# Two constant-vector product chunks of layer 1 moved behind layer 0's output projection, expert gathers moved behind stores, last sums by tile, last output in halves

## The chip, the cores and the metric

One core of one Trainium2 chip runs the kernel. The metric is the time of one execution on the device in microseconds (us); the number for the kernel before is the median of three runs.

## What is computed

Two layers of a backbone with 128 prompt tokens and 256 latent tokens, model width 1024. In each layer a normalized input is multiplied by w_in and goes through three kinds of attention, the branches are merged and multiplied by w_out, and a mixture of 16 experts follows. Each of the layer's norms and residual sums is modulated by six sections of a vector that comes from the conditioning vector alone:

```python
def _modulation(cond, ada_w, ada_b):
    m = jax.nn.silu(cond) @ ada_w + ada_b
    return jnp.split(m, 6, axis=-1)
...
def _latent_layer(x, mod, p, ...):
    sh1, sc1, g1, sh2, sc2, g2 = mod
    h = _rms(x, p["norm1_g"]) * (1 + sc1) + sh1
...
    x = x + g1 * _merge_branches(o_na, o_swa, o_ret, ga, gs, gre, p)
    h2 = _rms(x, p["norm2_g"]) * (1 + sc2) + sh2
    return x + g2 * _hier_moe(h2, p)
```

Section 1 is sc1, the scale of a layer's first norm; section 0 is its shift; section 5 is g2. After both layers the tokens are normalized once more and written out, with the caches and the state.

## The kernel before, in words

The 384 tokens are three tiles of 128 rows (t0 is the prompt, t1 and t2 the latents). Every weight chunk passes through shared memory slots: four ring slots (ring), four more for expert weights (in arena and biasT), three for the start. SyncE (SP) alone issues these loads, in one list in the order in which their slots fall free; each load first waits on chunk_done until TensorE has used the chunk that lay in its slot, and a load that waits holds all that stand behind it. The names of chunks are (kind, layer, ...): ada is a 256-column quarter of a section of the modulation (1 MB, 8 matmuls), z and g are w_in, br and out are four chunks each of the branch matrices and of w_out, gate, up and down are an expert's three matrices.

TensorE's order after the attention of layer l is: the four br chunks (L1158); in layer 0 only, ada(1,1,2) and ada(1,1,3) (L762); the four out chunks (L1176), which in layer 0 hold the row sums (mod_sums, L776) and the transposes (mod_columns, L785) of layer 1's scale; ada(l,5,0) and ada(l,5,1); two constant products without a use (keep_clock, L837); the transposes for the second norm (L847); the router (L1200 and on); ada(l,5,2..3) and ada(l+1,0,·); then the experts. Weights of z, br and out are split in fp32 high and low parts by ScalarE (w_hi, L625, L627) and VectorE (w_lo, L634, L637), one quarter of a chunk at a time, before TensorE can use them; L2555 on ScalarE splits the merged branches and marks the end of br.

In iteration e the experts' loop multiplies expert e by gate and up (L1259), turns the inputs of expert e+1 (inputs_turned, L1249) and multiplies expert e-1 by down (L1313). The tokens of an expert are a block of 96 rows. GpSimd (POOL) gathers a block's rows (load_block, L2818) into one of four buffers and stores the rows that come out (L2841); both are indirect transfers on POOL's own DMA queue, and POOL issues them in program order. Block 0 comes through a product on chip, blocks 1 to 15 through gathers. Store b waits until VectorE has written the output of block b; gather b waits on xgT_psum until the block that lay in its buffer has been turned. VectorE's batch L2150 makes the low parts of the down matrix's operand for the next product.

At the end of a layer POOL gathers each token's two expert rows (L2861, six gathers) and VectorE adds them: two adds into x for t0 (L2241), one add of the pair for t1 and t2 (L2247); then it adds what TensorE has summed in PSUM, in halves of 512 columns (half_summed, L2254), and x_ready tells that a tile is done. At the very end ScalarE takes squares (L2339), POOL takes roots (L2685, L2686), VectorE multiplies (L2287), and three transfers write the tiles.

## Time and profile before

| what | value |
|---|---|
| median of 3 runs | 1148.36 us (1146.9 to 1148.57) |
| profiled execution, own time | 1150.64 us |
| its span in the trace | 1148.7 us |
| mean granted TensorE clock | 0.988 of full speed |
| TensorE (PE) busy | 1074.0 us, 93% |
| VectorE (DVE) busy | 677.6 us, 59% |
| ScalarE (ACT) busy | 437.0 us, 38% |
| GpSimd (POOL) busy | 195.3 us, 17% |
| DMA | 267.03 MB, mean 232 GB/s |

All times below come from the one profiled execution and are counted from the start of its span. "Idle, released by" names the instruction that ended a wait. A DMA's landing is counted from its issue.

### The profile page before, as it was taken

The numbers are of one execution on the slowest core, as the hardware profiler recorded it, in microseconds if no ns is written. First come the engines' busy times: TensorE is split into PE (matmuls) and PEld (weight loads), VectorE is DVE, ScalarE is ACT, GpSimd is POOL, SyncE is SP. The second block draws the span as 40 slices with busy tenths as digits, with TensorE's granted clock in tenths as the row PEclk, the third lists the DMA queues.
The fourth block names the chain that finished last, engine by engine and source line by source line (L and its number), as shares of the span: only waits on it lengthen the run. The fifth ranks groups of instructions, "written<-read, shape, count | busy, mean of one in ns | idle before, by whom it ended". The sixth has DMA issues, their size and how long they took to land.

```text
span 1148.7 us, 23634 instructions
## 1 busy us (share of the span) xinstructions
PE 1074.0 (93%) x9841; PEld 891.5 (78%) x9841; DVE 677.6 (59%) x1465; ACT 437.0 (38%) x940; POOL 195.3 (17%) x232
## 2 busy tenths in 40 slices
PE   4999999999998999999989999999999998999994
PEld 2677778889996678878857677788999886888782
DVE  3534555655475557767683336655455857686676
ACT  4343245543433423333342233565234433332331
POOL 0021160001021131221121112300010301432103
PEclk9999999999999999999999999999999999999998
DMA  9989999222457589999756998611243367899965
GB/s 322 353 220 231 243 296 334 76 69 84 141 190 280 184 303 345 381 367 368 289 185 201 243 240 244 175 54 58 79 128 128 118 249 262 301 357 371 374 269 184
DMA packets 136751, 267.03 MB, mean 232 GB/s; under 512 B 9990, under 2 KB 92086, under 8 KB 128448
## 3 DMA queue, kind: packets, MB, share of 16 engines
q1 hardware_dynamic: 119280, 220.18, 55.9%
q0 software_dynamic: 16608, 43.13, 13.5%
q10 hardware_dynamic: 752, 2.15, 0.5%
q8 instruction: 81, 1.33, 0.5%
q14 instruction: 30, 0.25, 0.1%
HBM read 249.76 MB, written 26.76 MB: 241 GB/s over the span
## 4 chain that ended last, share of the span: by engine, by line
PE 70%; DMA 16%; DVE 7%; ACT 3%; issue 2%; POOL 1%; SPq 0%; DVEq 0%; POOLq 0%; ACTq 0%
PE ps L1035 17%; PE ps L830 16%; PE ps L1259 8%; PE ps L1158 6%; DMA biasT<-in_w_down 6%; PE ps L1313 4%; PE ps L1176 4%; DMA arena<-in_w_down 4%; PE ps L762 3%; DMA ring<-in_w_in 2%; PE ps L979 2%; PE ps L1019 2%; PE ps L1001 2%; DMA ring<-in_w_out 1%; DMA arena<-in_ada_w 1%
## 5 line engine op out<-in xcount | busy, mean ns | idle before, releaser
L637 DVE TENSOR_TENSOR w_lo<-ring,w_hi 128x512 fp32r<-128x512 f32 x128 | 87.6, 690 | 141.1 <-ACT w_hi L627 141.1
L627 ACT ACTIVATE w_hi<-ring 128x512 fp32r<-128x512 f32 x128 | 80.0, 630 | 205.9 <-PE ps L830 139.8
L634 DVE TENSOR_TENSOR w_lo<-ring,w_hi 128x512 fp32r<-128x512 f32 x128 | 88.4, 692 | 106.9 <-ACT w_hi L625 106.9
L1035 PE MATMUL ps<-h_hi,w_hi 128*128 128x384 f32 x384 | 134.5, 350 | 4.7 <-ACT arena L2497 4.7
L625 ACT ACTIVATE w_hi<-ring 128x512 fp32r<-128x512 f32 x128 | 80.3, 629 | 144.6 <-PE ps L1035 104.4
L1035 PE MATMUL ps<-h_lo,w_hi 128*128 128x384 f32 x384 | 129.3, 337 | 0.0
L1035 PE MATMUL ps<-h_hi,w_lo 128*128 128x384 f32 x384 | 129.2, 336 | 0.0
L830 PE MATMUL ps<-w_hi,h_hi 128*128 128x512 f32 x288 | 116.3, 404 | 7.1 <-DVE w_lo L637 3.9
L830 PE MATMUL ps<-w_lo,h_hi 128*128 128x512 f32 x288 | 113.2, 393 | 0.0
L830 PE MATMUL ps<-w_hi,h_lo 128*128 128x512 f32 x288 | 112.9, 392 | 0.0
L1259 PEld LDWEIGHTS ps<-arena,ring 128*64 128x64 f32 x1920 | 80.1, 137 | 5.7 <-issue 5.7
L1259 PE MATMUL ps<-arena,ring 128*64 128x96 f32 x1920 | 83.6, 247 | 0.1
L1035 PEld LDWEIGHTS ps<-h_hi,w_hi 128*128 128x128 f32 x384 | 72.7, 189 | 8.8 <-ACT arena L2497 6.4
L830 PEld LDWEIGHTS ps<-w_hi,h_hi 128*128 128x128 f32 x288 | 54.3, 189 | 29.4 <-issue 16.3
L1035 PEld LDWEIGHTS ps<-h_lo,w_hi 128*128 128x128 f32 x384 | 72.7, 189 | 0.0
L1035 PEld LDWEIGHTS ps<-h_hi,w_lo 128*128 128x128 f32 x384 | 72.5, 189 | 0.0
L830 PEld LDWEIGHTS ps<-w_hi,h_lo 128*128 128x128 f32 x288 | 54.5, 189 | 12.0
L830 PEld LDWEIGHTS ps<-w_lo,h_hi 128*128 128x128 f32 x288 | 54.5, 189 | 10.5
L2841 POOL DMA_INDIRECT scratch_ys<-arena,row_i x28 | 33.4, 1193 | 147.6 <-DVE arena L2131 144.3
L2150 DVE TENSOR_TENSOR h_lo<-ring,h_hi 128x512 fp32r<-128x512 f32 x64 | 40.0, 686 | 30.0 <-ACT h_hi L2617 30.0
L2617 ACT ACTIVATE h_hi<-ring 128x512 fp32r<-128x512 f32 x64 | 35.0, 619 | 59.3 <-DMA ring<-in_w_down 59.3
L1313 PE MATMUL ps<-h_hi,w_hi 128*96 128x512 f32 x120 | 49.1, 409 | 7.4 <-DVE h_lo L2150 7.4
(354 smaller groups left out, 2153.5 us busy)
## 6 DMA issues: line engine op xcount, KB each, us to landing
ring<-in_w_in SPq DMA_DIRECT2D x48, 1024.0 KB, 6.6
ring<-in_ada_w SPq DMA_DIRECT2D x38, 1024.0 KB, 10.0
ring<-in_w_down SPq DMA_DIRECT2D x18, 1024.0 KB, 17.8
ring<-in_w_up SPq DMA_DIRECT2D x16, 1024.0 KB, 18.0
ring<-in_w_gate SPq DMA_DIRECT2D x14, 1024.0 KB, 19.1
arena<-in_w_gate SPq DMA_DIRECT2D x10, 1024.0 KB, 16.6
ring<-in_w_out SPq DMA_DIRECT2D x8, 1024.0 KB, 5.1
arena<-in_w_up SPq DMA_DIRECT2D x8, 1024.0 KB, 17.1
```

What stands on the lines that cost most here:

```text
L625: eng.activation(gate_weights(w_hi, q), ring[:, slot, k0:k0 + 4, j * P:(j + 1) * P], ACT.Copy).then_inc(whi_ready, 1)
L627: eng.activation(w_hi[:, q % 2], ring[:, slot, 2 * q:2 * q + 2, :], ACT.Copy).then_inc(whi_ready, 1)
L634: eng.tensor_tensor(gate_weights(w_lo, q), ring[:, SLOT[seg, l, c], k0:k0 + 4, j * P:(j + 1) * P], gate_weights(w_hi, q).bitcast(F32), ALU ...
L637: eng.tensor_tensor(w_lo[:, q % 2], ring[:, SLOT[seg, l, c], 2 * q:2 * q + 2, :], w_hi[:, q % 2].bitcast(F32), ALU.subtract).then_inc(wlo_ ...
L830: mm = pe.matmul(ps[:, b + t, :], hx[:, k, t * P:(t + 1) * P], wx[:, q % 2].rearrange("p k c -> p (k c)"), start=(k == 0 and n == 0), stop ...
L1035: mm = pe.matmul(ps[:, bank, 0:TOK], gate_weights(wx, q)[:, kk, :], hx[:, k, :], start=(k == 0 and n == 0), stop=(k == KT - 1 and n == 2))
L1158: mm = pe.matmul(ps[:, bank, 0:TOK], gate_weights(wx, q)[:, kk, :], ox[:, k, :], start=(first and n == 0), stop=(last and n == 2))
L1176: mm = pe.matmul(ps[:, 3 * (s // 2) + t, :], zx[:, k, t * P:(t + 1) * P], wx[:, q % 2].rearrange("p k c -> p (k c)"), start=(k == 0 and n ...
L1259: mm = pe.matmul(ps[at:at + HD, bank, (2 * part + j) * CAP:(2 * part + j + 1) * CAP], w[:, k, j * P + at:j * P + at + HD], hgT[:, par, k, ...
L1313: mm = pe.matmul(ps[0:CAP, 4 + 2 * (e % 2) + half, :], a_piece(ax, e % 2)[:, j * CAP:(j + 1) * CAP], down_piece(wx, i), start=(j == 0 and ...
L2150: dve.tensor_tensor(down_piece(h_lo, i), down_source(l, e, q), down_piece(h_hi, i).bitcast(F32), ALU.subtract).then_inc(down_lo, 1)
L2617: act.activation(down_piece(h_hi, i), down_source(l, e, q), ACT.Copy).then_inc(down_hi, 1)
```

## The change

Five things change.

1. Layer 0 only: the chunks ada(1,1,2) and ada(1,1,3) are loaded and multiplied after ada(0,5,1), in the place of keep_clock, and no longer between br and out. So the four out chunks take the slots that br frees.
2. The sums, transposes and columns of layer 1's scale (mod_sums, mod_columns and VectorE's part) move from the out chunks of layer 0 to the experts' iteration e = 3, as those of the shift stand at e = 1. Their rows lie in kd meanwhile, copied by ScalarE before the router.
3. The last sums of both layers: rows of t0 and the pair of t1 come first, then both halves of t0 and of t1, then pair and halves of t2.
4. The last tile's final multiplication and its transfer are made in two halves.
5. Gather b+4 stands behind store b; before, gather b+6 stood ahead of store b (and gathers 4 and 5 ahead of all stores).

```diff
-        order += early[0:2] + [("br", l, s) for s in range(4)] + early[2:4] + [("out", l, s) for s in range(4)]
-        order += [("ada", l, 5, c) for c in range(4)]
+        order += early[0:2] + [("br", l, s) for s in range(4)] + [("out", l, s) for s in range(4)]
+        order += [("ada", l, 5, c) for c in (0, 1)] + early[2:4] + [("ada", l, 5, c) for c in (2, 3)]
...
-                if l + 1 < DEPTH:
-                    ada_chunk(l + 1, 1, 2)
-                    ada_chunk(l + 1, 1, 3)
...
-                        if l + 1 < DEPTH and (s, q) == (2, 1):
-                            mod_sums(l + 1, 1)
-                        if l + 1 < DEPTH and (s, q) == (3, 0):
-                            mod_columns(l + 1, 1)
...
-                keep_clock(6, 2)
+                if l + 1 < DEPTH:
+                    ada_chunk(l + 1, 1, 2)
+                    ada_chunk(l + 1, 1, 3)
+                else:
+                    keep_clock(6, 2)
                 norm_transposes(l, 1)
+                if l + 1 < DEPTH:
+                    pe.wait_ge(moved_row, MOVED_ROW[l + 1, 1])
...
-                    if e == 1 and l + 1 < DEPTH:
-                        mod_sums(l + 1, 0)
+                    if e in (1, 3) and l + 1 < DEPTH:
+                        if e == 3:
+                            pe.wait_ge(y_second, blocks(l, 1) + 2)
+                        mod_sums(l + 1, e // 2)
...
+                rows_summed(0)
+                rows_summed(1)
+                linked()
+                for t in range(TILES):
+                    if t == TILES - 1:
+                        rows_summed(t)
+                        linked()
+                    link(half_summed(t, 0))
+                    half_summed(t, 1).then_inc(x_ready, 1)
...
+                for c0, c1 in ((0, D),) if t < TILES - 1 else ((0, D // 2), (D // 2, D)):
+                    dve.scalar_tensor_tensor(out=xn[:, t, c0:c1], in0=x[:, t, c0:c1], scalar=rstd[:, t:t + 1], in1=fing[:, c0:c1],
+                                             op0=ALU.mult, op1=ALU.mult).then_inc(fin_ready, 1)
...
-                load_block(4)
...
-                pool.wait_ge(xgT_psum, l * N_EXP + 2)
-                load_block(5)
                 for b in range(STORED):
-                    if b + 6 < N_EXP:
-                        pool.wait_ge(xgT_psum, l * N_EXP + b + 3)
-                        load_block(b + 6)
                     pool.wait_ge(y_first, l * N_EXP + b + 2)
                     pool.wait_ge(y_second, l * N_EXP + b + 2)
                     pool.indirect_dma_start(a["ys"], ...)
+                    if b + 4 < N_EXP:
+                        pool.wait_ge(xgT_psum, l * N_EXP + b + 1)
+                        load_block(b + 4)
```

On SyncE, the loads from the end of layer 0's br chunks to its first expert stood so (in_ada_w x2 are the two chunks of layer 1's scale, of the x8 behind the second in_w_out the first four are ada(0,5,·)):

```order
L700 DMA ring<-in_ada_w 128x8x256 [waits chunk_done] x2
L697 DMA ring<-in_w_out 128x4x512 [waits chunk_done] x2
L700 DMA arena<-in_w_gate 128x2048 [waits zT_ready,br_read,chunk_done]
L700 DMA arena<-in_w_up 128x2048
L700 DMA biasT<-in_w_gate 128x2048 [waits chunk_done]
L700 DMA biasT<-in_w_up 128x2048 [waits chunk_done]
L697 DMA ring<-in_w_out 128x4x512 [waits chunk_done] x2
L700 DMA ring<-in_ada_w 128x8x256 [waits chunk_done] x8
```

After the change the same stretch of SyncE reads:

```order
L707 DMA ring<-in_w_out 128x4x512 [waits chunk_done] x4
L710 DMA arena<-in_w_gate 128x2048 [waits zT_ready,br_read,chunk_done]
L710 DMA arena<-in_w_up 128x2048
L710 DMA biasT<-in_w_gate 128x2048 [waits chunk_done]
L710 DMA biasT<-in_w_up 128x2048 [waits chunk_done]
L710 DMA ring<-in_ada_w 128x8x256 [waits chunk_done] x10
```

The third and fourth out chunk no longer stand behind the four expert loads, and the two ada loads stand behind these, where each waits for an out chunk to be used.

On POOL, the first gathers and stores of the experts (arena<-scratch_xs is a gather, scratch_ys<-arena a store) stood so before:

```order
L2818 DMA arena<-scratch_xs,token_i 96x1024 [waits xgT_psum,rows_ready]
L2818 DMA arena<-scratch_xs,token_i 96x1024 [waits xgT_psum]
L2841 DMA scratch_ys<-arena,row_i 2304x1024 [waits y_second,y_first]
L2818 DMA arena<-scratch_xs,token_i 96x1024 [waits xgT_psum]
L2841 DMA scratch_ys<-arena,row_i 2304x1024 [waits y_second,y_first]
```

After the change the same place of POOL reads:

```order
L2839 DMA scratch_ys<-arena,row_i 2304x1024 [waits y_second,y_first,rows_ready]
L2822 DMA arena<-scratch_xs,token_i 96x1024 [waits xgT_psum]
L2839 DMA scratch_ys<-arena,row_i 2304x1024 [waits y_second,y_first]
L2822 DMA arena<-scratch_xs,token_i 96x1024 [waits xgT_psum]
L2839 DMA scratch_ys<-arena,row_i 2304x1024 [waits y_second,y_first]
```

The gather that stood ahead of a store is a block further on than the one that now stands behind it, and it now waits in the queue for what the store waits for.

On VectorE, the last sums of layer 1 (x<-x,arena and arena<-arena are the gathered rows, x<-...,ps the halves) stood so before:

```order
L2247 TENSOR_TENSOR arena<-arena 128x1024 [waits yg_loaded3,yg_loaded2]
L2247 TENSOR_TENSOR arena<-arena 128x1024 [waits yg_loaded5,yg_loaded4]
L2254 TENSOR_TENSOR x<-x,ps 128x512 [waits summed,dve_chain]
L2254 TENSOR_TENSOR x<-arena,ps 128x512 [waits summed] x2
L2254 TENSOR_TENSOR x<-x,ps 128x512 [waits summed]
L2254 TENSOR_TENSOR x<-arena,ps 128x512 [waits summed] x2
```

After the change, on VectorE at the same place:

```order
L2256 TENSOR_TENSOR arena<-arena 128x1024 [waits yg_loaded3,yg_loaded2]
L2263 TENSOR_TENSOR x<-x,ps 128x512 [waits summed,dve_chain]
L2263 TENSOR_TENSOR x<-x,ps 128x512 [waits summed]
L2263 TENSOR_TENSOR x<-arena,ps 128x512 [waits summed] x2
L2256 TENSOR_TENSOR arena<-arena 128x1024 [waits yg_loaded5,yg_loaded4]
L2263 TENSOR_TENSOR x<-arena,ps 128x512 [waits summed,dve_chain]
```

The pair of t2, with its wait for the last two gathers, moved behind the halves of t0 and t1.

## Rows read from the trace of the kernel before

**Rows 1.** The page: busy time by engine, and GB/s in 40 slices.

```profile
PE 1074.0 (93%) x9841; PEld 891.5 (78%) x9841; DVE 677.6 (59%) x1465; ACT 437.0 (38%) x940; POOL 195.3 (17%) x232
...
GB/s 322 353 220 231 243 296 334 76 69 84 141 190 280 184 303 345 381 367 368 289 185 201 243 240 244 175 54 58 79 128 128 118 249 262 301 357 371 374 269 184
```

**Rows 2.** Chain of waits, 340 to 400 us: start, length, what.

```profile
356.30 14.33 DMA ring<-in_w_out
...
378.78 0.57 PE ps L776 x8
```

**Rows 3.** Groups on TensorE, 366 to 378 us: busy, mean ns, idle, its releaser.

```profile
L1176 PE MATMUL ps<-w_hi,h_hi 128*128 128x512 f32 x9 | 4.6, 511 | 4.3 <-DVE w_lo L637 4.3
```

**Rows 4.** Stretches: length, engines' busy us, granted clock, DMA share, GB/s.

```profile
370.00:377.00 7.00, 4.84 (x12) 3.81 (x13) 3.19 (x5) 1.78 (x3) 0.00 (x0) 0.52 1.09 356
377.00:392.00 15.00, 15.00 (x72) 11.54 (x70) 7.75 (x14) 5.00 (x12) 0.19 (x1) 1.00 0.25 80
```

**Rows 5.** Lines L2555, L762 (both layers) and L847: ns, first and last start.

```profile
L2555 ACT ACTIVATE h_hi<-work x4: 506/510/528, 349.0 to 350.8; 128x384 fp32r<-128x384 f32 x4
...
L2555 ACT ACTIVATE h_hi<-work x4: 507/512/525, 911.8 to 913.6; 128x384 fp32r<-128x384 f32 x4
...
L762 PE MATMUL ps<-ring,cond x32: 379/379/403, 392.0 to 393.6; 128*32 128x256 f32 x32
...
L762 PE MATMUL ps<-ring,cond x32: 379/379/403, 947.2 to 948.7; 128*32 128x256 f32 x32
...
L847 PE MATMUL ps<-cst,work x24: 272/273/299, 396.6 to 399.2; 128*128 128x128 f32 x24
```

**Rows 6.** Ring loads on SyncE issued from 383.0 to 392.6 us, two ada chunks:

```profile
DMA to landing us min/median/max: 5.3/5.6/5.9
```

**Rows 7.** Stretches at layer 1's start, columns as in rows 4.

```profile
595.00:599.00 4.00, 0.95 (x5) 0.78 (x5) 3.25 (x7) 3.50 (x7) 0.00 (x0) 0.99 0.00 0
599.00:602.40 3.40, 3.40 (x10) 2.62 (x9) 2.48 (x4) 1.77 (x3) 0.00 (x0) 0.51 0.00 0
```

**Rows 8.** Experts by line: turnings (987 to 1043 us), stores of layers 0 and 1, layer 1's landings.

```profile
L1249 PEld LDWEIGHTS ps<-cst,arena x56: 138/140/144, 987.9 to 1042.9; 96*128 96x128 f32 x56
...
L2841 POOL DMA_INDIRECT scratch_ys<-arena,row_i x14: 911/934/1112, 442.1 to 566.0; - x14
...
L2841 POOL DMA_INDIRECT scratch_ys<-arena,row_i x14: 911/933/3517, 993.6 to 1115.7; - x14
...
DMA to landing us min/median/max: 3.6/8.2/11.1
```

**Rows 9.** One store of layer 1, and VectorE's batch beside it.

```profile
L2841 POOL DMA_INDIRECT scratch_ys<-arena,row_i x1: 3502/3502/3502, 1011.6 to 1011.6; - x1
...
L2150 DVE TENSOR_TENSOR h_lo<-ring,h_hi x4: 679/681/683, 1011.8 to 1013.6; 128x512 fp32r<-128x512 f32 x4
```

**Rows 10.** Layer 0's first four gathers, back to back on POOL, and their landings.

```profile
L2818 POOL DMA_INDIRECT arena<-scratch_xs,token_i x4: 957/966/1076, 419.9 to 423.8; - x4
...
DMA to landing us min/median/max: 8.4/12.2/15.9
```

**Rows 11.** Last sums of layer 0 by line, and the idle time ahead of L2254.

```profile
L2247 DVE TENSOR_TENSOR arena<-arena x2: 1218/1219/1220, 584.4 to 586.9; 128x1024 f32<-128x1024 f32 x2
...
L2254 DVE TENSOR_TENSOR x<-x,ps x2: 686/688/689, 582.5 to 583.8; 128x512 f32<-128x512 f32 x2
...
  PE ps L1366: 2.5, 2
```

**Rows 12.** Chain of waits, 1118 to 1149 us.

```profile
1126.51 6.54 DMA arena<-scratch_ys,slot_i
...
1141.18 1.28 POOL msq L2685
```

**Rows 13.** Lines L2339 and L2287 at the end: ns, first and last start.

```profile
L2339 ACT ACTIVATE work<-x x3: 1040/1042/1057, 1136.9 to 1139.0; 128x1024 f32<-128x1024 f32 x3
...
L2287 DVE SCALAR_TENSOR_TENSOR work<-x,rstd,biasT x3: 1284/1285/1285, 1139.1 to 1143.1; 128x1024 f32<-128x1024 f32 x3
```

More of the change, by code:

```diff
@@ L547, in build, with summed_rows @@
                 ADA_ROW[item[1:3]] = 2 * (len(ADA_ROW) + 1)
-        MODS = [("pair", p) for p in range(4)] + [(0, 2), (0, 3), (0, 4), (1, 1), (1, 0), (1, 2), (1, 3), (1, 4)]
+        MODS = [("pair", p) for p in range(4)] + [(0, 2), (0, 3), (0, 4), (1, 0), (1, 1), (1, 2), (1, 3), (1, 4)]
         TURNED = [one for one in MODS if one[1] != 2 or one[0] == "pair"]
         MROW = {0: 0, 1: 0, 2: 0, 3: 1, 4: 0, 5: 1}
+        def summed_rows(l, sec):
+            return kcT[:, 0:2, :].rearrange("p n c -> p (n c)") if (l, sec) == (1, 0) else mod_rows
         def modulated(l, which):
@@ L585, in part_turned, with rows @@
             return ps[:, 2 + k // 2, k % 2 * 256:k % 2 * 256 + 256]
+        def rows(l, sec, c0, c1):
+            if (l, sec) == (1, 1):
+                return kd[:, :, :].rearrange("p n c -> p (n c)")[:, c0:c1]
+            return mrow[:, row_of(l, sec) + c0:row_of(l, sec) + c1]
         def row_of(l, sec):
@@ L730, in _ @@
             sp.wait_ge(fin_ready, 3)
-            sp.dma_start(out["y_sample"][0][P:2 * P, :], xn[:, 2, :]).then_inc(x_loaded, 16)
-            sp.wait_ge(x_loaded, 80)
+            sp.dma_start(out["y_sample"][0][P:2 * P, 0:D // 2], xn[:, 2, 0:D // 2]).then_inc(x_loaded, 16)
+            sp.wait_ge(fin_ready, 4)
+            sp.dma_start(out["y_sample"][0][P:2 * P, D // 2:D], xn[:, 2, D // 2:D]).then_inc(x_loaded, 16)
+            sp.wait_ge(x_loaded, 96)
         @block.tensor
@@ L752, in ada_chunk @@
                 elif moved(l, sec) and c % 2 == 0:
[L753 removed]
+                    if (l, sec, c) in ((0, 5, 0), (1, 1, 2)):
+                        pe.wait_ge(moved_row, 1)
+                    elif sec != 1:
                         pe.wait_ge(moved_row, MOVED_ROW[l, sec] - 2 + c // 2)
[L755 to L756 removed]
                 elif c % 2 == 0:
@@ L776, in mod_sums @@
                     mm = pe.matmul(ps[32 * j:32 * j + 32, 7, 0:256], group32[:, :],
-                                   mrow[:, row_of(l, sec) + 256 * j:row_of(l, sec) + 256 * (j + 1)],
+                                   rows(l, sec, 256 * j, 256 * (j + 1)),
                                    start=True, stop=True, tile_position=(0, 32 * j))
@@ L1351, in _ @@
                     down(e - 1)
-                    if e == 1 and l + 1 < DEPTH:
-                        mod_columns(l + 1, 0)
+                    if e in (1, 3) and l + 1 < DEPTH:
+                        mod_columns(l + 1, e // 2)
                 def onto_itself(t, half):
@@ L1952, in _ @@
                             x_update(q // 2)
-                    if s == 2 and l + 1 < DEPTH:
-                        mod_row_copy(l + 1, 1)
-                if l + 1 < DEPTH:
-                    modulation(l + 1, 1)
                 for t in range(TILES):
@@ L2196, in _ @@
                     activation_low(e)
-                    if e == 1 and l + 1 < DEPTH:
-                        mod_row_copy(l + 1, 0)
+                    if e in (1, 3) and l + 1 < DEPTH:
+                        mod_row_copy(l + 1, e // 2)
                     output_copied(e - 1)
-                    if e == 1 and l + 1 < DEPTH:
-                        modulation(l + 1, 0)
+                    if e in (1, 3) and l + 1 < DEPTH:
+                        modulation(l + 1, e // 2)
                     if e == 3:
@@ L2254, in half_summed, with rows_summed @@
                     return dve.tensor_tensor(x[:, t, cols], other, ps[:, 2 * t + half, :], ALU.add)
[L2256 to L2280 removed]
+                def rows_summed(t):
+                    if t in IN_PRODUCTS[l]:
+                        pair_summed(t)
+                    else:
+                        link(row_added(t, 0))
+                        link(row_added(t, 1))
+                rows_summed(0)
[7 more added lines that the diff above has]
+                    half_summed(t, 1).then_inc(x_ready, 1)
+                linked()
+                if l + 1 < DEPTH:
+                    first_low_quarters(l + 1)
                 dve.wait_ge(x_ready, l * XR + XR + 1)
@@ L2352, in moved_rows @@
                     done(("ada", ll, sec, 2 * half + 1))
-                    at = row_of(ll, sec) + half * 512
-                    act.activation(mrow[:, at:at + 512], ps[:, ada_bank(ll, sec, half), :], ACT.Copy).then_inc(moved_row, 1)
+                    act.activation(rows(ll, sec, half * 512, (half + 1) * 512), ps[:, ada_bank(ll, sec, half), :], ACT.Copy).then_inc(moved_row, 1)
                 if l:
@@ L2560, in _ @@
                         hi_quarter(act, l, "out", s, q)
-                    if s == 1 and l + 1 < DEPTH:
-                        moved_rows(l + 1, 1, 1)
                 act.wait_ge(x_half, l * 2 + 2)
@@ L2571, in _ @@
                 moved_rows(l, 5, 0)
+                if l + 1 < DEPTH:
+                    moved_rows(l + 1, 1, 1)
                 norm(1)
```

36 lines of the change are left out of this document (4 added, 32 removed).

## The prediction, made before the changed kernel ran

> **What bounds the kernel now.** I read the page first, for the busy shares: TensorE is busy for 1074.0 us, 93% of the span [rows 1], so time can be won only where it stands idle, runs at a low clock, or where the end of the program hangs on others. Then I read the chain of waits and the groups around each of the five edits.
>
> The chain finds the largest hole in layer 0's out chunks. A w_out load is on it for 14.33 us from its issue at 356.30 us [rows 2]: it is the first of two that stand on SyncE behind four expert loads. TensorE is idle for 4.3 us until that chunk is split [rows 3], and right after, from 370 to 377 us, the granted clock is 0.52, the lower of its two levels, 1.2 GHz [rows 4]; the matmuls of that stretch take 511 ns on the mean [rows 3]. In the experts TensorE has no hole while transfers keep up: seven blocks are turned from 987.9 to 1042.9 us, so one takes at most 55.0 / 6 = 9.2 us [rows 8]; the later time is that of the last of a block's eight transposes, and I take 9.1. By the stores the mean is (566.0 − 442.1) / 13 = 9.53 us in layer 0 and (1115.7 − 993.6) / 13 = 9.39 in layer 1 [rows 8]; the rest is waiting for weights, where the page shows 345 to 381 GB/s [rows 1]. The end hangs on the last gathers, then on VectorE, ScalarE and POOL in turn [rows 12, 13].
>
> **Parts 1 and 2, layer 0 from br to the norm.** Layer 1 already runs as layer 0 now will: out straight behind br, nothing inside. From the first split of the merged branches to ada(l,5,0) it takes 947.2 − 911.8 = 35.4 us, layer 0 takes 392.0 − 349.0 = 43.0 [rows 5]. The difference, 7.6 us, holds the stall, the slow stretch behind it, the two ada chunks and the scale's sums. I take all of it: ada(0,5,0) starts at 384.4. What could keep the stall is a late landing of the out loads; but they no longer stand behind the expert loads, and layer 1's order has no such hole. If only the 4.3 us of the stall went, the gain would be 4.3; that is the lower bound.
>
> Then a new wait. ada(1,1,3) takes the slot of the last out chunk, so its load is issued only when that chunk is done, about when ada(0,5,0) starts, at 384.5. Two such loads, with little else under way, landed 5.3 and 5.9 us after issue [rows 6]; I take 5.9: 390.4. Its eight matmuls then take half of what two chunks take, which is 393.6 + 0.4 − 392.0 = 2.0 [rows 5], so 1.0. Behind them in TensorE's queue stand the norm's transposes, now at about 391.5; they stood at 396.6 [rows 5]. The gain there is 5.1 us of the 7.6; with the lower landing it is 5.7, without a wait 7.6.
>
> In that wait TensorE has nothing: ada(0,5) and ada(1,1,2) end at 384.4 + 3.0 = 387.4, so it idles for about 3 us, where the constant products stood before. At layer 1's start it works for 0.95 of 4.00 us, and the granted clock is then 0.51 for 3.40 us [rows 7]. Half speed for 3.4 us of full work would cost 1.7 us; transposes and router are broken by waits for the other engines, so I take 0.8 (bounds 0 and 1.7). This part nets 5.1 − 0.8 = 4.3 us.
>
> Do the transfers follow? The 2 MB of the two chunks now load where the DMA share was 0.25 [rows 4], and the later loads are issued by TensorE's progress, so I leave the 4.3 whole. The sums come back at e = 3: 0.6 us of matmuls [rows 2] and two transposes. At layer 0's 9.53 us against 9.1, TensorE waits for weights anyway; I cost them at nothing, and at 0.8 if that cover is gone. ScalarE's copy of the rows is one more operation behind the last ada chunk; the router waits for it, but for the norm's copies, which stand behind it, as well.
>
> **Part 5, gathers behind stores.** A gather now waits in POOL's queue for what its store waits for, so its landing may come late for TensorE. The first store of layer 1 is issued 993.6 − 987.9 = 5.7 us after the turning of the block two behind it [rows 8], and the gather that follows is turned two blocks later: 2 × 9.1 − 5.7 = 12.5 us after the store's issue at TensorE's own pace. The store lands after 8.2 us in the median [rows 8]. Four gathers issued back to back land (15.9 − 8.4 + 3.9) / 3 = 3.8 us apart [rows 10], so the gather lands about 12.0 us after its store's issue: 0.5 us to spare in layer 1's first half, 2 × 9.53 − 5.7 − 12.0 = 1.4 in layer 0 on the mean.
>
> One thing speaks against that margin. A store's issue at 1011.6 took 3.50 us, where the median is 0.93: VectorE's batch of four ran from 1011.8 to 1014.3 beside it [rows 8, 9]. The batch starts right behind a store's issue, and now a gather's issue falls into it. The Trainium skill, page "SBUF — State Buffer", section "SBUF: two separate sides", says that GpSimd and VectorE lock a shared pair of ports against each other and that GpSimd cannot write the descriptors of its own queue's transfers while VectorE holds them. The long issue agrees with it; by that rule every gather behind a store would be held by the batch. A held gather reaches the queue 3.5 us after the store's issue, still ahead of the store's landing at 8.2, so the landing at 12.0 stands if the queue works in order. The longest store landing is 11.1 [rows 8]: a gather behind such a one lands at 14.9, 2.4 us late. I charge two of these less what slow weights cover: 0.7 us (bounds 0 and 5).
>
> **Part 3, layer 0's end.** The pair of t1 (1.2 us, at 584.4) moves ahead of the halves of t0, before which VectorE is idle for 2.5 us [rows 11]. It has shown no wait for its rows at 584.4; landed earlier, it costs nothing in the idle time, and t1, t2, the squares and roots of the next norm and layer 1's first products come 1.2 us earlier. Bounds 0 and 1.2; I take 1.1.
>
> **Parts 3 and 4, the end.** The last gather lands at 1126.51 + 6.54 = 1133.05 [rows 12], and the pair of t2 took its 1.2 us ahead of all six halves. Now the four halves of t0 and t1 come first (4 × 0.69 = 2.8 us by [rows 11]), then 1.2 + 1.4 us for t2. Were the four over when the gather lands, t2 would be done at 1135.7; if they all stood behind it, at 1138.4. They start when TensorE's sums are ready, which are late in layer 0 too (the 2.5 us idle, [rows 11]), so I take 1137.4. The squares of t2 start there and no longer third in a row at 1139.0 [rows 13]: 1.6 us (bounds 0.6 and 3.3). The roots of t0 and t1 are over by then, so that of t2 does not queue; the POOL operation took 1.28 us beside VectorE's multiplication [rows 12], and may again. The last multiplication (1.28 us [rows 13]) is as long in two halves, but its transfer is half the size. I add 1.0 for both: 2.6 us (bounds 0.6 and 4.3).
>
> **The sum.** −4.3 + 0.7 − 1.1 − 2.6 = −7.3 us. The profiled execution took 1150.64, so it would take 1143.3; it lies 2.3 above the median of 1148.36, from which I forecast 1141.0 us.
>
> **The rivals.** First, the transfers take layer 0's gain back: the experts wait for weights for most of layer 0, and if the two chunks' 2 MB are not hidden, they cost 2 / 0.367 = 5.7 us at the experts' rate [rows 1], more than the 4.3. For it speaks the rate of slices 15 to 18; against it the share of 0.25 where the loads now fall [rows 4]. The sum is then −3.0, the time 1145.4; with the whole 5.7 lost 1146.7.
>
> Second, more is won: no clock drop (0.8), the gathers in time (0.7), the lower landing (0.6) and half of the way to the end's upper bound (0.8): −10.2, 1138.2. For it speaks that each has a bound there; against it, that rows 7 show the drop.
>
> Third, slower: the gather loop sets the experts' pace. If the batch's hold of 3.5 − 0.93 = 2.6 us adds to the landing, each gather lands at 14.6 and a block takes (5.7 + 14.6) / 2 = 10.15 us; over twelve gathers in each layer that is 12 × (10.15 − 9.53) + 12 × (10.15 − 9.39) = 16.6 us, time 1157.6. It turns the sum slower from a landing of 13.8 on, where 12 × (5.7 + 13.8 − 18.92) is 7. For it speaks the held store, against it that the queue is busy with the store meanwhile. This is what the skill's rule would give if the hold could not hide.
>
> **Chances.** The forecast 0.58 (1138.5 to 1144), transfers 0.15, more 0.15, slower 0.12. The range from 1137.5 to 1146.5 leaves out the slower rival and the far ends of the others. A measurement of this kernel can tell about 0.2% from no change, 2.3 us; below 1146.1 lie most of the forecast's cases, the second rival and half of the first: 0.79; within 0.2% 0.10, slower 0.11.
>
> **What would show it.** Right: TensorE's wait ahead of L1176 in layer 0 gone; ada(0,5,0) near 384.4, transposes near 391.5, with an idle time of some 3 us between and a low clock behind; the last multiplication over near 1137 in the profiled execution, where it was over at 1143.1 + 1.3 = 1144.4 [rows 13]. Wrong: an idle time ahead of L1249 in every block, with a gather as its releaser; loads of layer 0's experts that land as late as before; a wait of VectorE for the pair of t1.

## The result and the profile after

The changed kernel takes 1142.47 us in the median of five runs (1140.95 to 1143.31), the kernel before 1148.36 beside it: a ratio of 0.9935 (95% interval 0.9915 to 0.9956). Twelve later runs of it, beside the kernel before once more, gave 0.9952 (0.9937 to 0.9967). The forecast was 1141.0, −7.3 us; measured are −5.9 and −6.2 by the medians, −7.5 and −5.5 by the ratios. The size came out near, but not by the sum that was written down: the step from layer 0's br to its router gave about half of its term, the term for layer 0's end does not show in the changed kernel's traces, and the charge for the gathers was not paid. These errors have both signs, so that the sum came near is in part luck.

The traces must be compared by stage, not by span. The profiled execution after has a span of 1139.1 us, 9.6 less than that of before, because the one lies below its median and the other above it; single executions of one kernel differ by several us, and they do so in the start, in layer 1's first products and in the experts. The page's first line, of the changed kernel ([rows 1] of before):

```profile
PE 1067.7 (94%) x9837; PEld 889.2 (78%) x9837; DVE 677.7 (59%) x1466; ACT 436.9 (38%) x940; POOL 200.8 (18%) x232
```

TensorE is busy for 6.3 us less than before, layer 0's two constant products (2.0 us) among it.

Layer 0, from br to the router, as the chain of waits of the changed kernel has it:

```profile
383.75 6.93 DMA ring<-in_ada_w
390.68 0.04 issue
390.73 1.93 PE ps L774 x16
392.66 4.37 PE ps L859 x24
397.03 0.07 issue
397.10 2.44 PE ps L1211 x16
```

No w_out load stands on it any more [rows 2]. In its place stands the load of ada(1,1,3), issued at 383.75 us when the last out chunk is done and landed 6.93 us later; behind it the last ada chunk takes 1.93 us (its eight matmuls are sixteen records in the trace), the norm's transposes 4.37 us. By engine and clock (columns as in [rows 4]), from the wait to the router:

```profile
384.00:391.00 7.00, 2.72 (x52) 1.39 (x47) 4.56 (x7) 2.50 (x7) 2.95 (x5) 0.86 0.83 267
391.00:397.00 6.00, 6.00 (x40) 4.59 (x32) 1.96 (x6) 2.48 (x6) 0.00 (x0) 0.59 1.07 368
```

TensorE is busy for 2.72 of 7 us, and then without a pause for 6 us at a granted clock of 0.59, so mostly at the lower of its two levels, 1.2 GHz. The wait itself is the one of this row (waits of TensorE, 340 to 404 us: total, times, longest):

```profile
PE ps L774 <- DMA ring<-in_ada_w: 4.3, 1, 4.3
```

The stage's two ends, the split of the merged branches on ScalarE and the first router product (first and last start; [rows 5] have the one of before):

```profile
L2559 ACT ACTIVATE h_hi<-work x4: 508/508/523, 348.3 to 350.1; 128x384 fp32r<-128x384 f32 x4
```
```profile
L1211 PE MATMUL ps<-arena x16: 482/483/484, 397.1 to 399.1; 128*32 128x384 f32 x16
```

That is 48.8 us.

Before, the split was at 349.0 [rows 5] and the first router product at 399.9 (the row below, from the trace of before): 50.9. The gain is 2.1 us.

```profile
L1200 PE MATMUL ps<-arena x16: 482/483/484, 399.9 to 401.8; 128*32 128x384 f32 x16
```

In layer 0's experts TensorE waited before for VectorE's low part of the down matrix (h_lo is the buffer's name), that is for weights (waits of TensorE from 430 to 570 us, before):

```profile
PE ps L1313 <- DVE h_lo L2150: 4.4, 6, 1.1
```

After the change it waits for gathers and for weights (422 to 566 us):

```profile
PE ps L1260 <- DMA arena<-scratch_xs,token_i: 2.2, 3, 1.5
PE ps L1324 <- DVE h_lo L2159: 1.7, 1, 1.7
```

Layer 1's experts, before and after, in the same view:

```profile
PE ps L1313 <- DVE h_lo L2150: 3.0, 4, 0.8
```
```profile
PE ps L1260 <- DMA arena<-scratch_xs,token_i: 1.8, 2, 1.0
PE ps L1324 <- DVE h_lo L2159: 0.5, 2, 0.3
```

At layer 0's end TensorE's wait for VectorE's sums, 0.9 us before, has grown (570 to 600 us):

```profile
PE ps L849 <- DVE x L2263: 3.1, 1, 3.1
PE ps L842 <- issue: 2.6, 1, 2.6
```

And the end of the program, by the chain of waits:

```profile
1118.14 6.08 DMA arena<-scratch_ys,slot_i
...
1124.32 1.24 DVE arena L2256
...
1125.57 1.89 DVE x L2263 x4
...
1127.97 1.23 DVE arena L2256
...
1130.54 1.16 ACT work L2344 x2
...
1132.05 1.44 POOL rstd L2690
1133.50 0.02 issue
1133.52 0.75 DVE work L2292
1134.27 0.66 DVEq L207
```

The transfer on the chain is now that of t1's rows, the pair of t2 runs behind the four halves, its squares follow at once, and the multiplications of t0 and t1 are over when its root is ready.

### The profile page after: what moved, and what is told of

Read it like the earlier page. It is cut to its first block, busy times and chain, and to the rows that moved or that the text cites. A ratio compares the mean times of both kernels' runs of the same rounds, so it can differ in the third digit from the quotient of the medians.

```text
span 1139.1 us, 23626 instructions
## 1 busy us (share of the span) xinstructions
PE 1067.7 (94%) x9837; PEld 889.2 (78%) x9837; DVE 677.7 (59%) x1466; ACT 436.9 (38%) x940; POOL 200.8 (18%) x232
## 4 chain that ended last, share of the span: by engine, by line
PE 69%; DMA 16%; DVE 7%; ACT 3%; issue 2%; POOL 2%; SPq 0%; DVEq 0%; POOLq 0%; ACTq 0%
PE ps L1047 17%; PE ps L842 16%; PE ps L1270 8%; PE ps L1170 6%; PE ps L1185 5%; PE ps L1324 4%; DMA arena<-scratch_xs,token_i 4%; DMA biasT<-in_w_down 4%; DMA ring<-in_w_in 3%; PE ps L774 2%; DMA scratch_xs<-work 2%; PE ps L991 2%; PE ps L1031 2%; PE ps L1013 2%; PE ps L1260 1%
## 5 line engine op out<-in xcount | busy, mean ns | idle before, releaser
L2839 POOL DMA_INDIRECT scratch_ys<-arena,row_i x28 | 39.5, 1412 | 201.0 <-DVE arena L2140 201.0
L2631 ACT ACTIVATE arena<-ps 128x192 f32<-128x192 f32 x32 | 10.4, 325 | 108.4 <-PE ps L1270 108.3
L1270 PEld LDWEIGHTS ps<-arena 128*64 128x64 f32 x1152 | 48.0, 137 | 4.6 <-issue 4.5
```

The source lines that it names most:

```text
L1270: mm = pe.matmul(ps[at:at + HD, bank, (2 * part + j) * CAP:(2 * part + j + 1) * CAP], w[:, k, j * P + at:j * P + at + HD], hgT[:, par, k, ...
L2839: pool.indirect_dma_start(a["ys"], bass.IndirectOffsetOnAxis(ap=row_i[0:CAP, b:b + 1], axis=0), yb[:, b % 4, :], None, bounds_check=BLOCKS ...
```

## The experiments

Every kernel was timed against the kernel before on the same chip, so the ratio with its 95% interval is the measure; the median of the kernel before was 1150.57, 1149.51 and 1148.42 us in the three groups below, each of four kernels on one chip. The ratio is an estimate over the single runs and not the quotient of the two medians, from which it differs by up to 0.2%; where the two disagree, the ratio and its interval decide.

**Each part undone, and another way to the same end.** First the gathers:

```diff
+                load_block(4)
...
+                pool.wait_ge(xgT_psum, l * N_EXP + 2)
+                load_block(5)
                 for b in range(STORED):
+                    if b + 6 < N_EXP:
+                        pool.wait_ge(xgT_psum, l * N_EXP + b + 3)
+                        load_block(b + 6)
...
-                    if b + 4 < N_EXP:
-                        pool.wait_ge(xgT_psum, l * N_EXP + b + 1)
-                        load_block(b + 4)
```

Expected: 

> The changed kernel with gathers ordered as before (gather b+6 ahead of store b, gathers 4 and 5 early). Theory A, from comparing the two traces: the gathers' new place moves row transfers out of the stretch in which the experts wait for weights, worth 1.9 us in layer 0 and 1.5 in layer 1 net of the late gathers; then undoing it gives back 3.4 us: about 2.5 us below the kernel before, 1145.9. Theory B: those 3.4 us are the variation of one profiled execution from another and the gathers are worth nothing or a loss of about 0.7, as forecast; then the time stays 5.9 to 6.6 us below the kernel before, 1141.8 to 1142.5. In the trace A expects TensorE's waits ahead of the down products for weights back at 4 or more in layer 1 and no wait for a gather.

Measured: 1143.90 us, ratio 0.9941 (0.9922 to 0.9960), 6.7 us below before by the medians, as the whole change does. Theory B holds for the time, with nothing rather than a loss; A's 2.5 us below lies outside of the interval. The waits themselves are nearly as A said (TensorE, layer 0's experts; in layer 1 it waits 3.8 us for weights and once 0.8 us for a gather):

```profile
PE ps L1324 <- DVE h_lo L2159: 4.0, 5, 1.7
PE ps L1270 <- DVE arena L2039: 0.7, 1, 0.7
PE ps L1260 <- DMA arena<-scratch_xs,token_i: 0.4, 1, 0.4
```

So the gathers' new place turned waits for weights into waits for gathers of about the same size.

Second, the load order and the sums in the out chunks:

```diff
+        order += early[0:2] + [("br", l, s) for s in range(4)] + early[2:4] + [("out", l, s) for s in range(4)]
+        order += [("ada", l, 5, c) for c in range(4)]
-        order += early[0:2] + [("br", l, s) for s in range(4)] + [("out", l, s) for s in range(4)]
-        order += [("ada", l, 5, c) for c in (0, 1)] + early[2:4] + [("ada", l, 5, c) for c in (2, 3)]
...
```

Expected: 

> The changed kernel with the two ada chunks back between br and out and the sums back in the out chunks (parts 1 and 2 undone, the rest kept). Theory A: the stage from br to the router is worth only 2.1 to 2.8 us, as the wait for the last ada chunk and the low clock behind it took 5 of the 7.6 us back: time about 3.3 us below the kernel before, 1145. Theory B: the stage is worth the 4.3 us of the forecast or more and the rest of the change worth the difference: 1.6 us below before, 1146.8. Theory C: the experts' transfers level it out and it is worth nothing: 5.9 us below, 1142.5.

Measured: 1146.38 us, ratio 0.9977 (0.9959 to 0.9995). Against 0.9935 to 0.9952 for the whole change, parts 1 and 2 are worth 0.25 to 0.42%, 3 to 5 us, with an uncertainty of some 3; the medians give 2 us. In its trace the stage from br to the router takes 50.8 us again. A's 2.1 to 2.8 and B's 4.3 cannot be told apart by this time; C, that it is worth nothing (0.9949), lies outside the interval.

Third, the last sums and the last output:

```diff
-                rows_summed(0)
-                rows_summed(1)
-                linked()
-                for t in range(TILES):
-                    if t == TILES - 1:
-                        rows_summed(t)
...
+                if l + 1 < DEPTH:
+                    for t in range(TILES):
+                        if t in IN_PRODUCTS[l]:
+                            pair_summed(t)
...
```

Expected: 

> The changed kernel with the last sums and the last output as before (parts 3 and 4 undone). Theory A: the two ends are worth 1.3 us at layer 0's end and 2.5 us at the end of the program, both behind everything that transfers could level out, so the time rises by 3.8 us, to 2.1 below the kernel before, 1146.3. Theory B: layer 0's part is taken back by later waits and only the end's 2.5 us count: 3.4 below, 1145.0.

Measured: 1148.53 us, ratio 0.9993 (0.9971 to 1.0014): 2.0 us below before by the medians, 0.8 by the ratio, so A's 2.1 lies within the interval and B's 3.4 just outside. Against 0.9935 to 0.9952 the sums and the last output are worth 5 to 7 us by the times, with an uncertainty of some 3; that they are a larger part of the change than parts 1 and 2 is not shown. Its chain shows the old end:

```profile
1123.33 6.43 DMA arena<-scratch_ys,slot_i
...
1129.86 1.24 DVE arena L2254
...
1133.63 2.20 ACT work L2346 x4
...
1137.89 1.28 POOL msq L2691
...
1139.85 1.28 DVE work L2294
```

From the landing of the last rows (1123.33 + 6.43 = 1129.76) to the start of the last multiplication it takes 10.1 us, as before (1133.05 to 1143.1, [rows 12, 13]). In the changed kernel the last rows are not on the chain at all.

Fourth, the other way: ada chunks and sums where they were, but on SyncE the third and fourth out load ahead of the four expert loads, by one number in the key that sorts the loads (parts 3 to 5 kept):

```diff
-        earlier = max(earlier, SEQ["br", item[1], 3])
+        earlier = max(earlier, SEQ["br", item[1], 3] + (2 if item[1] + 1 < DEPTH else 0))
```

Expected: 

> Parts 3 to 5 kept, the two ada chunks and the sums back between br and out as before, but on SyncE the loads of the third and fourth out chunk stand ahead of the four expert loads. Theory A: the stall was one of SyncE's order alone, so out runs without a hole, ada(0,5,0) starts near 385, the constant products stay in their place, the norm's transposes start about 4.6 us later, near 389.5, at full clock, and the router about 4.5 us earlier than in the changed kernel: about 10 us below the kernel before, 1138. Theory B: the experts' transfers take it back: about 5 us below, 1143. Theory C: the stall stays, since the slots are free too late: as the kernel with parts 1 and 2 undone.

Measured: 1139.75 us, ratio 0.9925 (0.9897 to 0.9954), 10.8 below by the medians, 8.6 by the ratio. Theory A. The loads of the third and fourth out chunk, issued at 349.3 and 350.1 us, landed after 7.8 and 9.6 us, well before they are needed, and its router begins at 392.3:

```profile
DMA to landing us min/median/max: 7.8/8.7/9.6
```
```profile
L1202 PE MATMUL ps<-arena x16: 482/483/484, 392.3 to 394.2; 128*32 128x384 f32 x16
```

From the end of br's last product (348.2) that is 44.1 us, 6.8 less than before and 3.5 to 4.7 less than the changed kernel's two traces (47.6 and 48.8).

**The yardstick, the wait, and the gathers' distance.** The changed kernel again, unedited.

Expected: 

> The changed kernel itself once more, beside the next three on one chip, as their yardstick. By the first comparison it lies 5.9 us below the kernel before, ratio 0.9935; both theories of the next runs expect 0.992 to 0.996.

Measured: 1143.27 us, ratio 0.9952 (0.9937 to 0.9967), within the range.

Then the wait for the last ada chunk, filled with work that has no use:

```diff
                 if l + 1 < DEPTH:
+                    keep_clock(6, 4)
                     ada_chunk(l + 1, 1, 2)
                     ada_chunk(l + 1, 1, 3)
```

Expected: 

> The changed kernel with four constant products (keep_clock) between ada(0,5,1) and ada(1,1,2), which fill the wait for the last ada chunk. Theory A: the norm's transposes run at half clock for want of work before them (4.4 us where the kernel before took 2.8) and the router's start loses with them; with the wait filled, the transposes take 2.8 us again and the time falls by 1.5 us against the changed kernel. Theory B: the stage hangs on the last ada chunk's landing at 390.7 and on the other engines behind it, and the clock costs nothing: no change; if the products delay ada(1,1,2), up to 0.5 us slower.

Measured: 1140.95 us, ratio 0.9937 (0.9916 to 0.9959), 2.3 us below the changed kernel by the medians; the intervals overlap, so the trace has to tell. The norm's transposes in its stretch at full clock, and its router:

```profile
389.80:392.70 2.90, 2.83 (x29) 2.62 (x26) 2.08 (x6) 2.34 (x6) 0.00 (x0) 1.00 0.98 353
```
```profile
L1212 PE MATMUL ps<-arena x16: 482/483/484, 392.7 to 394.8; 128*32 128x384 f32 x16
```

From br's end (346.8) to the router it takes 45.9 us, 1.7 and 2.9 less than in the two traces of the changed kernel. The load's landing is not the reason: counted from br's end, the last ada chunk starts at 42.0 us here and at 42.4 and 42.1 in those two. From there to the router it takes 3.9 us here, 6.4 and 5.5 there. Theory A by the traces: the low clock cost 2.5 and 1.6 us, and useless products give it back; the times alone don't tell it.

Then gathers with one more block of time:

```diff
+                load_block(4)
...
-                    if b + 4 < N_EXP:
-                        pool.wait_ge(xgT_psum, l * N_EXP + b + 1)
-                        load_block(b + 4)
+                    if b + 5 < N_EXP:
+                        pool.wait_ge(xgT_psum, l * N_EXP + b + 2)
+                        load_block(b + 5)
```

Expected: 

> The changed kernel with gather b+5 (not b+4) behind store b and gather 4 issued early, so each gather has one more block of time. Theory A: the experts' waits only changed their kind, from weights (before, and with the gathers undone: 3.8 to 4.0 us a layer ahead of the down products) to gathers (2 us a layer ahead of the turnings); with one block more the waits for gathers are gone, those for weights come halfway back, and the time is 1 us below the changed kernel at most. Theory B: the late gathers cost their full 4 us and nothing comes back: 4 us below the changed kernel. Theory C: moving the row transfers later is what pays, and half of it is lost: 1 us above it.

Measured: 1142.28 us, ratio 0.9943 (0.9923 to 0.9963), no difference from the yardstick that the intervals show. Layer 0's experts wait like this:

```profile
PE ps L1324 <- DVE h_lo L2159: 2.4, 4, 0.9
PE ps L1270 <- DVE arena L2039: 0.7, 1, 0.7
PE ps L1260 <- DMA arena<-scratch_xs,token_i: 0.6, 1, 0.6
```

The waits for gathers nearly go, those for weights come partly back, as A said. B's 4 us lie at the edge of what the two intervals leave open.

Last of the group, the new load order with the old gathers (the edits of the fourth and of the first run together).

Expected: 

> The run with the out loads ahead of the expert loads (ada chunks and sums between br and out as before, sums and last output changed), with the gathers as before too. Theory A: the gathers' order moves the time by less than 1 us either way, so it lies within 1 us of that run, about 10 us below the kernel before. Theory B: with TensorE 5 us earlier at the experts the weights are later against it, the waits for weights grow, and the old order costs 2 to 4 us here: 7 us below.

Measured: 1138.78 us, ratio 0.9921 (0.9897 to 0.9945), beside 0.9925 with the new gathers. Theory A by the medians: the gathers' order makes no difference there that these runs can tell; B's 7 us below (0.9939) still lies within the interval. This is the fastest kernel of the study, with an interval that overlaps those of its two neighbours.

**The remaining terms alone.** Layer 0's last sums as before, layer 1's kept:

```diff
-                rows_summed(0)
-                rows_summed(1)
+                ahead = 1 if l + 1 < DEPTH else 2
+                for t in range(ahead):
+                    rows_summed(t)
                 linked()
                 for t in range(TILES):
-                    if t == TILES - 1:
+                    if t >= ahead:
                         rows_summed(t)
```

Expected: 

> The changed kernel with layer 0's last sums tile by tile as before, layer 1's kept. Theory A: in all traces so far the time from the first turning of layer 0's experts to layer 1's first product is 168.5 to 172.2 us, with either order of gathers and of sums (169.7 before, 169.8 after): it is set by the transfers and the row gathers at its end, so the sums' order there is worth nothing: within 1 us of the changed kernel, about 6 us below the kernel before. Theory B: it is worth the 1.1 us of the forecast or more: 4.8 us below or less.

Measured: 1145.30 us, ratio 0.9972 (0.9957 to 0.9987), beside 0.9954 in the same group for the next run. By the medians the order there is worth 1.9 us (theory B), and A's 6 us below (0.9948) lies outside of this interval; its trace shows none of it: from the first turning of the experts to layer 1's first product it has 168.2 us, the shortest of all fourteen traces. The intervals of the two runs overlap. By the times this stays open; what the traces say of it stands further down.

The last output in one piece, with one transfer on SyncE in place of two:

```diff
-                for c0, c1 in ((0, D),) if t < TILES - 1 else ((0, D // 2), (D // 2, D)):
+                for c0, c1 in ((0, D),):
...
```

Expected: 

> The changed kernel with the last multiplication and transfer in one piece. Theory A: the last half's transfer is hardly shorter than a whole one's and the last multiplication ends at the same time, so the halves are worth at most 0.5 us and the end's gain is that of the sums' order: 5.5 us or more below the kernel before. Theory B: the halves are worth 1 us or more: 5.0 below or less.

Measured: 1143.41 us, ratio 0.9954 (0.9937 to 0.9972). Against 0.9935 and 0.9952 that is nothing that can be told, and the trace says why (the multiplications, then the last transfer, of this run; then the last transfer of the changed kernel):

```profile
L2290 DVE SCALAR_TENSOR_TENSOR work<-x,rstd,biasT x3: 1279/1284/1285, 1130.8 to 1133.8; 128x1024 f32<-128x1024 f32 x3
...
DMA to landing us min/median/max: 2.6/2.6/2.6
```
```profile
DMA to landing us min/median/max: 2.3/2.3/2.3
```

The two halves take 0.75 + 0.66 = 1.41 us where the whole takes 1.28, and half the bytes land 0.3 us sooner: 0.2 us are left.

Out loads first with gather b+5, parts 3 and 4 kept (the edits of the fourth and of the seventh run).

Expected: 

> Out loads ahead of the expert loads (ada chunks and sums as before), sums and last output as changed, gather b+5 behind store b. Theory A: the stage from br to the router is the place that counts and the gathers' order is worth less than 1 us: about 10 us below the kernel before, within 1 us of the two runs with that load order, 3 to 4 below the changed kernel. Theory B: the experts level out whatever the stage ahead of them wins in the long run: 6 us below, as the changed kernel.

Measured: 1140.32 us, ratio 0.9930 (0.9906 to 0.9955), 8.1 below by the medians: within what the two others with that load order gave, though B's 6 us lies in the interval too.

And the one number in the sort key alone, on the kernel before.

Expected: 

> The kernel before with nothing changed but SyncE's order: the third and fourth out load ahead of the four expert loads in layer 0. Theory A: this alone closes the hole in the out chunks and keeps the norm's chain, worth 6.8 us from br to the router by the traces: about 6 us below the kernel before, as much as the whole change. Theory B: without the new sums at layer 0's end and the new gathers the experts and the row gathers take 3 us or more of it back: 3.5 us below.

Measured: 1141.79 us, ratio 0.9934 (0.9912 to 0.9957), 6.6 us below by the medians: theory A. Its stretch from the split to the router:

```profile
L2555 ACT ACTIVATE h_hi<-work x4: 506/510/530, 350.6 to 352.3; 128x384 fp32r<-128x384 f32 x4
```
```profile
L1200 PE MATMUL ps<-arena x16: 482/483/484, 394.6 to 396.5; 128*32 128x384 f32 x16
```

44.0 us. B's 3.5 us below (0.9970) is out. One number on SyncE gives what the whole change gave.

## What the stages add up to

Worked out from the first starts of four lines in each trace: end of br's last product to first router product of layer 0; first turning of layer 0's experts to layer 1's first z product; first to last turning of layer 1's experts; last turning to the end of the last multiplication. A turning is the first transpose of its block.

| kernel | br to router | experts 0 to z | experts 1 | to the end |
|---|---|---|---|---|
| before | 50.9 | 169.7 | 128.6 | 35.1 |
| changed | 48.8 | 169.8 | 126.5 | 33.3 |
| changed, again | 47.6 | 171.8 | 127.3 | 33.8 |
| gathers undone | 49.2 | 172.2 | 129.1 | 32.3 |
| load order undone | 50.8 | 169.0 | 127.8 | 32.3 |
| sums and output undone | 47.7 | 168.8 | 127.1 | 37.3 |
| wait filled | 45.9 | 170.2 | 127.8 | 32.5 |
| gather b+5 | 48.7 | 169.7 | 127.1 | 32.3 |
| layer 0's sums undone | 48.7 | 168.2 | 128.4 | 33.1 |
| output in one piece | 48.9 | 170.1 | 128.4 | 32.2 |
| out loads first | 44.1 | 170.9 | 128.5 | 32.3 |
| out loads first, old gathers | 44.1 | 168.5 | 127.4 | 32.3 |
| out loads first, gather b+5 | 44.0 | 170.6 | 126.0 | 32.5 |
| out loads first alone | 44.0 | 168.9 | 128.1 | 35.6 |

The first column moves with the load order and the clock alone, the last with the sums of layer 1. The second does not follow any of the five parts: it scatters from 168.2 to 172.2 us over all fourteen traces, with old and new gathers, old and new sums. What TensorE wins inside it, it waits for at its end in the changed kernel: the turnings end 4.3 us earlier than before, but the six row gathers are issued at the same time as before (first and last start; before, then after):

```profile
L2861 POOL DMA_INDIRECT arena<-scratch_ys,slot_i x6: 933/970/1107, 570.5 to 576.9; - x6
```
```profile
L2862 POOL DMA_INDIRECT arena<-scratch_ys,slot_i x6: 939/994/1220, 570.4 to 577.3; - x6
```

They wait for the last store to land. It was issued at 566.0 us before and at 562.9 after the change, and landed so (before, then after):

```profile
DMA to landing us min/median/max: 3.7/3.7/3.7
```
```profile
DMA to landing us min/median/max: 6.7/6.7/6.7
```

So TensorE's wait grew to 3.1 us there. All fourteen traces divide alike: where SyncE issued the first w_in load of layer 1 at least 0.7 us behind that store, it landed after 3.7 to 4.4 us (before, load order undone, out loads first with old gathers, out loads first alone); in the other ten, with that load from 0.9 us ahead of the store to 0.1 us behind it, after 6.0 to 8.3 us. No run moved that load alone.

## Why the prediction was right in sum and where it was not

**What bounds the kernel, and the stall.** Right. From the split to ada(0,5,0) the changed kernel takes 383.6 − 348.3 = 35.3 us, layer 1 took 35.4. The stall was one of SyncE's order, which the run with one changed number shows by itself.

**The new wait (forecast: transposes 5.1 us earlier, load landed after 5.9).** The mechanism was right, the size not. The load landed after 6.93 us, in a stretch whose DMA share is 0.83 (the row above), where the two loads that gave the 5.3 and 5.9 had shares of 0.25 and 0.65 around them; the wait was 4.3 us, not 3. Three more ada loads were issued within 3 us behind it; whether these slowed it is not shown.

**The clock (forecast 0.8 us, bounds 0 and 1.7).** This is the step that failed most. The last ada chunk took 1.93 us and not 1.0, the transposes 4.37 where the kernel before took 2.8: 2.5 us, outside of the bounds; in the changed kernel's second trace it was 1.6 us, twice the forecast. I had assumed that the other engines break this stretch up; TensorE is busy in it for 6.00 of 6 us. The run with the wait filled shows that it is the clock and not the landing. So parts 1 and 2 net 2.1 to 3.3 us in the traces and not 4.3.

**Transfers and the sums at e = 3 (forecast: nothing).** Borne out as far as the scatter allows: from the router to the first turning it takes 28.9 us, where it took 28.5, the experts of layer 0 with the sums in them 169.8 against 169.7 in a scatter of 4, and undoing the load order loses time. The reason given holds for the first of the two chunks alone: the second was loaded where the DMA share is 0.83 and not 0.25.

**The gathers (forecast: +0.7 us, landing 12.0 us after the store's issue).** The gathers whose landing the trace has came in 9.7 to 12.9 us behind the store's issue, and the one behind the longest hold was turned only 13.8 us behind it, so gathers were late in some blocks, as the margin of 0.5 us allowed. The lateness was named, the relief was not: the experts' weights land sooner after their issue. One of nine groups of these loads in layer 0, before and then after the change (count, KB each, median us to landing):

```profile
ring<-in_w_up SPq DMA_DIRECT2D x7, 1024.0 KB, 19.3
```
```profile
ring<-in_w_up SPq DMA_DIRECT2D x7, 1024.0 KB, 16.3
```

Over the nine groups the medians are 18.9 to 21.8 us before, 13.9 to 18.7 after, and with the gathers alone undone 19.0 to 21.3 again. The waits for weights of 4.4 and 3.0 us fell by about as much as the waits for gathers grew. The time moved by nothing that the runs can tell.

**The hold of POOL's issue, and the slower rival.** Stores were held after the change too. Twenty of the 28 ran beside a batch of VectorE; eleven of these took 1.7 to 3.8 us and ended 0.2 to 0.8 us behind the batch's end, the other nine took 0.9 to 1.1 us. The longest was in layer 0:

```profile
L2839 POOL DMA_INDIRECT scratch_ys<-arena,row_i x1: 3782/3782/3782, 458.4 to 458.4; - x1
```

The block whose gather follows it was turned late (TensorE idle for 1.5 us, the longest wait for a gather above). But hardly a gather was held: their issue has a median of 0.97 us, with two at 1.37 and 1.50. Mostly the store's own issue lasted past the batch, so that the gather came behind both. The prediction took from the Trainium skill, page "SBUF — State Buffer", section "SBUF: two separate sides", that GpSimd cannot write descriptors while VectorE holds the shared ports, and concluded that the batch would hold each gather. That section of the Trainium skill says it of VectorE's two-port modes; of an operation with two inputs in SBUF, as those of this batch, it says that it contends with a GpSimd instruction that reads SBUF, and these transfers read their indices there. The trace agrees for the eleven stores and not for four gathers, which were issued 1.2 us into a batch and took 0.97 us. One of them (POOL, then VectorE):

```profile
L2822 POOL DMA_INDIRECT arena<-scratch_xs,token_i x1: 971/971/971, 1016.4 to 1016.4; - x1
```
```profile
L2159 DVE TENSOR_TENSOR h_lo<-arena,h_hi x4: 675/681/707, 1015.2 to 1017.1; 128x512 fp32r<-128x512 f32 x4
```

The measurement decides: a batch held some issues until it was over and let others through in its midst.

**Layer 0's end (forecast −1.1 us).** The pair of t1 did wait for its rows, 1.7 us at 580.8, which the prediction named as what would show it wrong. The step that failed is that the rows are there when the pair's turn comes: that hangs on the last store. In the four traces where it landed within 4.4 us, the time from the last turning to layer 1's first product is 37.8 us with the old sums (before, and out loads first alone) and 36.6 with the new ones (load order undone, out loads first with old gathers): 1.2 us, as forecast. Where it landed late, as in the changed kernel, this time is 38.7 and 39.9 us with the old sums and 39.5 to 42.8 with the new ones, and nothing is won. The times of the run with layer 0's sums undone say 1.9 us in favour of the new order; that disagreement stays open.

**The end (forecast −2.6 us).** Near in size: 35.1, 35.6 and 37.3 us with the old sums, 32.2 to 33.8 with the new ones, on the mean 32.6; the changed kernel's own two traces have 33.3 and 33.8. By its parts it was mostly the sums' order; the output in halves gave some 0.2 us of the 1.0 that I had added for it and the queue of roots.

The sum by what the traces show: −2.1 to −3.3 for parts 1 and 2, 0 for the experts of layer 0 and what follows them, about −0.6 for layer 1's experts (mean of the traces with new gathers against old, less than their scatter), −1.3 to −2.5 for the end (the changed kernel's own traces, and the mean of all with the new sums, against the trace of before). That is an estimate of −4.0 to −6.4 us, against −5.9 and −6.2 measured.

## What to carry to other kernels

A stall for a load is first to be looked for in the queue that issues it: here one number in the order on SyncE was worth as much as moving two chunks, their sums and a norm's cover. A product that was moved to make room must not land where it leaves TensorE without work just ahead of a chain of short operations; the low clock then charges the chain, and by the traces a few products without a use are cheaper than the pause. And where a stretch between two points takes the same time whatever is reordered in it, as the experts of layer 0 here, look for what takes the gain back at its end: here the landing of the last store, which was 2 to 4 us later wherever the next layer's first load was issued at about its time or ahead of it.

## What the runs showed of the hardware that I had not expected

After a pause of 4.3 us the granted clock was 0.59 over the next 6 us of full work, and that cost 2.5 us, more than half of the pause itself. Beside VectorE's batch, POOL's issue of a store took 3.5 and 3.8 us in two of 28 cases and 1.7 us in nine, each until just behind the batch's end, and a gather's issue passed in 0.97 us in its midst; what tells these cases apart was not found. In the fourteen traces the last store of layer 0, of 96 rows, landed after 3.7 to 4.4 us where a 1 MB load was issued 0.7 us or more behind it, and after 6.0 to 8.3 us where the load came at about its time or ahead of it.
